# One memory layout for the prior stage and the row stage of a hybrid decoder layer

**Profile.** How to read it: one execution, slowest core, us unless ns; L and a number is a source line. 1 busy time by engine, 2 the same in 40 slices (tenths; PEclk the granted TensorE clock), 3 DMA queues, 4 the chain that set the end, 5 groups by cost and what they waited for, 6 DMA issues and landing times.

```text
span 3225.7 us, 51385 instructions; the slowest of 8 cores (3193.5 to 3225.7 us)
## 1 busy us (share of the span) xinstructions
PE 3014.3 (93%) x18611; PEld 1531.9 (47%) x18611; DVE 1385.5 (43%) x2122; ACT 951.2 (29%) x1520; POOL 89.8 (3%) x143
## 2 busy tenths in 40 slices
PE   2999998789999799899999997999999999999998
PEld 1444444345544355545445444545545454555443
DVE  1467775344310244476866844522222222222333
ACT  3568773022311344312323244211111111111111
POOL 0000000000000000000000000000000000000000
PEclk9999999899999999899999998999999999999999
DMA  8465435865452799894434327631312222135553
GB/s 214 122 187 162 130 122 114 239 161 154 133 109 40 146 171 170 175 161 64 64 54 70 54 53 172 187 61 36 61 37 56 43 41 57 37 63 110 194 209 142
DMA packets 168500, 368.71 MB, mean 114 GB/s; under 512 B 80556, under 2 KB 116300, under 8 KB 148988
## 3 DMA queue, kind: packets, MB, share of 16 engines
q1 hardware_dynamic: 116032, 240.38, 27.7%
q0 software_dynamic: 49744, 108.24, 20.3%
q10 hardware_dynamic: 2480, 16.81, 1.3%
HBM read 399.43 MB, written 121.63 MB: 162 GB/s over the span
## 4 chain that ended last, share of the span: by engine, by line
PE 84%; ACT 5%; DMA 4%; issue 3%; DVE 3%; SPq 0%; DVEq 0%; ACTq 0%; POOLq 0%
PE bank L2544 21%; PE bank L1711 11%; PE bank L2550 7%; PE bank L2687 7%; PE bank L1217 7%; PE bank L983 5%; PE bank L427 4%; PE bank L547 4%; PE bank L994 3%; PE bank L2160 2%; PE bank L975 2%; PE bank L977 2%; DMA xr<-xs 1%; ACT hr L579 1%; DMA actA<-gnr 1%
## 5 line engine op out<-in xcount | busy, mean ns | idle before, releaser
L1711 PE MATMUL bank<-hTo,ringB 128*128 128x512 bf16 x1920 | 439.4, 384 | 11.2 <-DVE zfm L1428 6.2
L2580 DVE TENSOR_TENSOR mg<-bank,sg 128x512 f32<-128x512 f32 (+2 forms) x240 | 140.5, 585 | 634.6 <-PE bank L2550 590.7
L2563 ACT ACTIVATE sg<-bank 128x512 f32<-128x512 f32 (+2 forms) x240 | 123.1, 513 | 761.6 <-PE bank L2544 761.6
L2544 PE MATMUL bank<-hTo,ringB 128*128 128x512 bf16 (+1 forms) x1536 | 328.2, 367 | 6.8 <-DVE mTs L2566 6.8
L2544 PE MATMUL bank<-hTo,ringA 128*128 128x512 bf16 (+1 forms) x1536 | 326.7, 366 | 0.0
L1711 PEld LDWEIGHTS bank<-hTo,ringB 128*128 128x128 bf16 x1920 | 187.0, 99 | 230.9 <-issue 22.6
L2544 PEld LDWEIGHTS bank<-hTo,ringB 128*128 128x128 bf16 x1536 | 150.4, 98 | 168.1 <-issue 9.4
L2544 PEld LDWEIGHTS bank<-hTo,ringA 128*128 128x128 bf16 x1536 | 149.9, 98 | 159.8
L427 PE MATMUL bank<-khr,hr 128*128 128x512 bf16 x768 | 182.5, 379 | 13.9 <-DVE G L675 9.9
L547 PE MATMUL bank<-ringA,hTr 128*128 128x512 bf16 x768 | 177.5, 385 | 0.0
L1863 DVE TENSOR_TENSOR t2s<-bank,actA 64x512 f32<-64x512 f32 x192 | 132.3, 689 | 6.0
(11 more groups left out here) (434 smaller groups left out, 4273.2 us busy)
## 6 DMA issues: line engine op xcount, KB each, us to landing
xr<-xs SPq DMA_DIRECT2D x48, 1024.0 KB, 7.3
s_s<-c SPq DMA_DIRECT2D x72, 512.0 KB, 24.2
actA<-xs SPq DMA_DIRECT2D x32, 1024.0 KB, 5.8
Zs<-stg SPq DMA_DIRECT2D x69, 256.0 KB, 3.2
ringB<-w POOLq DMA_DIRECT2D x32, 512.0 KB, 5.3
y_own<-actA ACTq DMA_DIRECT2D x15, 1024.0 KB, 3.9
ringB<-wgm POOLq DMA_DIRECT2D x8, 1536.0 KB, 11.0
ringA<-wgm POOLq DMA_DIRECT2D x8, 1536.0 KB, 10.5
```

The source lines that it names most:

```text
L1711: m_ = te.matmul(b_main[x.gi % 3][:, :], lhsT=wch[:, n % 4, c, :], rhs=hTo[:, x.tb, c, :], start=c == 0, stop=c == NCH - 1)
L2544: m_ = te.matmul(bank[n % 4][:, 0:N], lhsT=wgt[k][:, br, c, :], rhs=rhs, start=c == 0, stop=c == NCH - 1)
L2563: sg_ok.up(se.activation(out=sg[n % 3][:, 0:N], in_=bank[n % 4][:, 0:N], func=AF.Sigmoid))
L2580: d = br_ok.up(ve.tensor_tensor(out=dst[:, 0:N], in0=bank[4 + n % 4][:, 0:N], in1=sg[n % 3][:, 0:N], op=ALU.mult))
```

**Starting point.**

- time, median of 3 runs: 3230.62 us (3227.41 to 3603.67)
- the profiled execution: time, span: 3226.97 us, 3225.7 us
- spans of the 8 cores: 3193.5 to 3225.7 us
- granted TensorE clock, mean of a core: 0.976 to 0.981
- TensorE busy: 3014.3 us (93%)
- VectorE busy: 1385.5 us (43%)
- ScalarE busy: 951.2 us (29%)
- the chain that ended last: TensorE 84%, ScalarE 5%, DMA 4%, issue 3%, VectorE 3%
- HBM traffic: 162 GB/s over the span

**Task.**

```python
D_MODEL = 2048; BATCH = 2; SEQ = 8192
h = _rmsnorm(x, g_norm)
z = h @ w_in                      # all branch inputs at once
gq, gk, gv, gr, ga, sq, sk, sv, sr, mq, mr, gts = jnp.split(z, cuts, axis=-1)
log_a = jax.nn.log_sigmoid((ga @ w_alpha2 + b_alpha)) / GLA_TAU
o_a, gla_s = _gla(gq, gk, gv, log_a, s0)            # linear attention, a recurrence over all earlier rows
y_a = (_rmsnorm(o_a, g_gla_out) * jax.nn.silu(gr)) @ w_proj_a
# branch B: dilated windows of (128,1), (512,4), (2048,16) over rope(sq), rope(sk), sv
# branch C: attention into 256 memory rows
x = x + (g_a * y_a + g_b * y_b + g_c * y_c) @ w_out
```

**Change tried.** Four things. The second buffer block of the row stage (`actA`, `hTo`) is now allocated before the prior stage, and the prior stage's rows, norm scale `gB` and transposed tiles are views of it, so that the norm scale stays where the row stage wants it. The first halo group is loaded by the prior stage's queue once the group of tiles before the last is done with its place, and TensorE's fence leaves out the final state copies, for which its second projection now waits. A key's turning is put behind the next projection of either kind. The second gate block has its own buffer `wx`, in which the rotary tables and the staging tiles lie before, and `ringA` is loaded with the second GLA value weights ahead of the gate stretch.

```diff
@@ fence @@
+        def fence(sync_only=(), te_later=()):
             for eng in (te, ve, se, ge, sy):
                 for s in sigs:
+                    if eng is te and s in te_later:
+                        continue
...
@@ prior stage: places @@
+        stH = ExitStack()
+        actA = sb(stH, "actA", [128, 8, T], BF16)
+        hTo = sb(stH, "hTo", [128, 4, NCH, 512], BF16)
+        r_hl0 = [ring_sig("row_halo_landed%d" % k) for k in range(4)]
...
-            xr = sb(st, "xr", [128, 3, D], F32)
-            gB = sb(st, "gB", [128, D], F32)
-            hr = sb(st, "hr", [128, 12, D], BF16)
-            hTr = sb(st, "hTr", [128, 3, NCH, 128], BF16)
+            flat = actA[:, :, :].bitcast(F32).rearrange("p a b -> p (a b)")
+            xr = [flat[:, k * D:(k + 1) * D] for k in (0, 1, 3)]
+            gB = flat[:, 2 * D:3 * D]
+            hr = hTo[:, 0:3].rearrange("p a b c -> p (a b c)").rearrange("p (n d) -> p n d", d=D)
...
-            Gb = hr[:, 0:4, :].rearrange("p a (b w) -> p (a b) w", w=512)
+            Gb = hr[:, 8:12, :].rearrange("p a (b w) -> p (a b) w", w=512)
...
+            def hr_at(n):
+
+                return (n + 8) % 12
...
@@ prior_sync @@
                 table_store(NTAB - 1)
+                for k in range(3):
+                    sy.wait_ge(ph_st[k].sem, ph_st[k].b + ph_st[k].n)
+                sy.wait_ge(p_g.sem, p_g.b + NCH * (NP // GRP - 1))
+                for j in range(4):
+                    r_hl0[j].land(sy.dma_start(out=hTo[:, 0].rearrange("p c t -> p (c t)").rearrange(
+                        "p (j c t) -> p j c t", j=4, c=NCH)[:, j, :, :], in_=HB[j]))
...
-            fence()
+            fence(te_later=(p_so,))
             retire(0)
...
@@ row stage @@
-            csr = [sb(st, "csrow%d" % k, [128, 2, 512], F32) for k in range(2)]
-            stg = [sb(st, "stg%d" % k, [128, 512], F32) for k in range(4)]
+            wx = sb(st, "wx", [128, NCH, 512], BF16)
+            wx32 = wx[:, :, :].rearrange("p c w -> p (c w)").bitcast(F32)
+            csr = [wx32[:, k * 1024:(k + 1) * 1024].rearrange("p (a w) -> p a w", a=2) for k in range(2)]
+            stg = [wx32[:, 2048 + k * 512:2048 + (k + 1) * 512] for k in range(4)]
...
-            wGR = [(ring[1], rg_ld[1], rg_ld[1].b + at[1] + 16), (ring[0], rg_ld[0], rg_ld[0].b + at[0] + 16)]
+            wGR = [(ring[1], rg_ld[1], rg_ld[1].b + at[1] + 16), (wx, r_gr, r_gr.b + 16)]
...
+            def row_bank(x):
+
+                return bank[2 + (x.gi + 4) % 5]
...
             def value_step(r, g):
...
                                   dst=Zs[r * 128:(r + 1) * 128, g * 512:(g + 1) * 512]))
+                if pend:
+                    swap_step()
...
                 ge.wait_ge(r_mm.sem, r_mm.b + done_at["V"])
-                ring_load(0, C_GR + 512)
                 ring_load(2, C_GK)
+                for k in range(4):
+                    ge.wait_ge(r_st[k].sem, r_st[k].b + 16 * ((n_st - k + 3) // 4))
+                ge.wait_ge(r_fin.sem, r_fin.b + n_rope)
+                r_gr.land(ge.dma_start(out=wx[:], in_=w512(C_GR + 512)))
                 ring_load(3, C_GQ)
+                ring_load(0, C_GV + 512)
                 ge.wait_ge(r_mm.sem, r_mm.b + done_at["GR0"])
                 ring_load(1, C_GV)
...
             def rows_sync():
-                halo_rows_load(0)
                 tables_load(0)
                 tables_load(1)
                 halo_rows_load(1)
                 row_load(0)
-                r_g.land(sy.dma_start(out=gB2, in_=half_rows(gnr[0:1, :].to_broadcast([128, D]))))
                 row_load(1)
...
@@ rows_tensor @@
+                    if x.gi == 1:
+                        te.wait_ge(p_so.sem, p_so.b + 4)
...
@@ GLA stage @@
             def gla_gpsimd():
-                ring_load(0, C_GV + 512)
                 ge.wait_ge(sm_mm.sem, sm_mm.b + 1)
```

More of the change, by code:

```diff
@@ L179, in retire @@
             del sigs[first:]
-        def fence(sync_only=()):
+        def fence(sync_only=(), te_later=()):
             for eng in (te, ve, se, ge, sy):
                 for s in sigs:
+                    if eng is te and s in te_later:
+                        continue
                     if s.n > s.fenced and (eng is sy or s not in sync_only):
@@ L288, in build_program @@
         MEM_K, MEM_KT, MEM_V, TAB0 = 6, 7, 10, 12
+        stH = ExitStack()
+        actA = sb(stH, "actA", [128, 8, T], BF16)
+        hTo = sb(stH, "hTo", [128, 4, NCH, 512], BF16)
+        r_hl0 = [ring_sig("row_halo_landed%d" % k) for k in range(4)]
         with ExitStack() as st:
-            xr = sb(st, "xr", [128, 3, D], F32)
-            gB = sb(st, "gB", [128, D], F32)
-            hr = sb(st, "hr", [128, 12, D], BF16)
-            hTr = sb(st, "hTr", [128, 3, NCH, 128], BF16)
+            flat = actA[:, :, :].bitcast(F32).rearrange("p a b -> p (a b)")
+            xr = [flat[:, k * D:(k + 1) * D] for k in (0, 1, 3)]
+            gB = flat[:, 2 * D:3 * D]
+            hr = hTo[:, 0:3].rearrange("p a b c -> p (a b c)").rearrange("p (n d) -> p n d", d=D)
+            hTr = hTo[:, 3].rearrange("p b c -> p (b c)")[:, 0:6144].rearrange("p (k c t) -> p k c t", k=3, c=NCH)
+            dkr = hTo[:, 3].rearrange("p b c -> p (b c)")[:, 6144:8192].bitcast(F32).rearrange("p (k w) -> p k w", k=2)
             ssr = sb(st, "ssr", [128, 4, 2], F32)
@@ L301, in build_program @@
             tEr = sb(st, "tEr", [128, 512], F32)
-            dkr = sb(st, "dkr", [128, 2, 512], F32)
             wv0 = sb(st, "wv0", [128, NCH, 512], BF16)
@@ L312, in build_program @@
             ssm = sb(st, "ssm", [128, 3, 2], F32)
-            Gb = hr[:, 0:4, :].rearrange("p a (b w) -> p (a b) w", w=512)
-            wv1 = xr[:, 0:2, :].bitcast(BF16).rearrange("p a (b w) -> p (a b) w", w=512)
+            Gb = hr[:, 8:12, :].rearrange("p a (b w) -> p (a b) w", w=512)
+            wv1 = flat[:, 0:2 * D].bitcast(BF16).rearrange("p (b w) -> p b w", w=512)
             tp = [bank[0].bitcast(BF16), bank[1].bitcast(BF16)]
@@ L363, in prior_sync @@
                     if n == 1:
-                        pg_ld.land(sy.dma_start(out=gB[:], in_=gnr[0:1, :].to_broadcast([128, D])))
+                        pg_ld.land(sy.dma_start(out=gB, in_=gnr[0:1, :].to_broadcast([128, D])))
                     if n >= 3:
@@ L370, in prior_sync @@
                                                   in_=xsmp[:, :] if i == 2 else mem[i * 128:(i + 1) * 128, :]))
-                    px_ld[n % 3].land(sy.dma_start(out=xr[:, n % 3, :], in_=tile_rows(n)))
+                    px_ld[n % 3].land(sy.dma_start(out=xr[n % 3], in_=tile_rows(n)))
                     if 4 <= n < 20:
@@ L416, in prior_transposes @@
                         c = half * 8 + cc
-                        t_ = te.transpose(tp[half][:, cc * 128:(cc + 1) * 128], hr[:, n % 12, c * 128:(c + 1) * 128],
+                        t_ = te.transpose(tp[half][:, cc * 128:(cc + 1) * 128], hr[:, hr_at(n), c * 128:(c + 1) * 128],
                                           identB)
@@ L426, in prior_piece @@
                 for i in range(GRP):
-                    m_ = te.matmul(b_g[P % 2][:, :], lhsT=hr[:, (GRP * q + i) % 12, c * 128:(c + 1) * 128],
+                    m_ = te.matmul(b_g[P % 2][:, :], lhsT=hr[:, hr_at(GRP * q + i), c * 128:(c + 1) * 128],
                                    rhs=khr[:, (GRP * q + i) % 8, :], start=i == 0, stop=i == GRP - 1)
@@ L505, in mem_norm @@
                 se.wait_ge(m_ld[i].sem, m_ld[i].b + 16)
-                a = m_na.up(se.activation(out=hr[0:m, 11, :], in_=mrows[i][0:m, :], func=AF.Square,
+                a = m_na.up(se.activation(out=hr[0:m, hr_at(11), :], in_=mrows[i][0:m, :], func=AF.Square,
                                           accum_out=ssm[0:m, i, 0:1]))
@@ L578, in prior_norm @@
                     se.wait_ge(p_h.sem, p_h.b + n - 3)
-                a = p_na.up(se.activation(out=hr[:, n % 12, :], in_=xr[:, n % 3, :], func=AF.Square,
+                a = p_na.up(se.activation(out=hr[:, hr_at(n), :], in_=xr[n % 3], func=AF.Square,
                                           accum_out=ssr[:, n % 4, 0:1]))
@@ L656, in prior_h @@
                 ve.wait_ge(p_rs.sem, p_rs.b + n + 1)
-                p_h.up(ve.scalar_tensor_tensor(out=hr[:, n % 12, :], in0=xr[:, n % 3, :], scalar=ssr[:, n % 4, 1:2],
-                                               in1=gB[:], op0=ALU.mult, op1=ALU.mult))
+                p_h.up(ve.scalar_tensor_tensor(out=hr[:, hr_at(n), :], in0=xr[n % 3], scalar=ssr[:, n % 4, 1:2],
+                                               in1=gB, op0=ALU.mult, op1=ALU.mult))
             def prior_khat(n):
@@ L709, in build_program @@
             prior_vector()
-            fence()
+            fence(te_later=(p_so,))
             retire(0)
-        stH = ExitStack()
-        actA = sb(stH, "actA", [128, 8, T], BF16)
-        hTo = sb(stH, "hTo", [128, 4, NCH, 512], BF16)
         stW = ExitStack()
@@ L743, in build_program @@
```

(15 more changed lines are left out.)

**Forecast.** TensorE was taken to set the pace, busy 3014.3 of 3225.7 us; four waits of 50.8 us plus some 5 us of restarts made 56 at most, 54 kept, giving 3176 us, between 3166 and 3192 us.

**After the run.** Change in run time: -0.46%.

The changed kernel took 3210.57 us in the median of 15 executions against 3230.62 us before; the ratio is 0.9954 with an interval of 0.9936 to 0.9972. It is faster, by about 15 to 20 us, where 54 us were forecast.

A forecast was written before the change was run, and what follows sets the result against it.

The forecast's parts named there:

- four waits of TensorE: Row stage start, staging copy, key borders and GLA: 8.3 + 12.3 + 16.3 + 13.9 = 50.8 us of idle time removed.
- restarts at a low clock: After the first, second and last waits: matmuls at a lower clock, some 5 us on top of the waits.
- The norm scale stays: Row stage: 12.3 us wait for VectorE's staging copy, itself behind the norm scale's load, goes because the load is gone.
- Own place for the second gate block: GLA: 13.88 us wait for second value weights goes, as they have the whole gate stretch to land.
- First halo group early: Row stage start: 8.3 us wait goes; group issued beside last prior matmuls, and TensorE no longer waits for final state copies.
- Keys turned one projection later: Row stage, three borders from value to key projections: 16.3 us of waits go, last key turned after one value projection.
- VectorE as the next limit: Row stage: VectorE stays close to full while rows and keys are mixed, so 54 us kept of 56.
- Nothing behind GLA changes: After GLA: the prediction names no gain or loss there; its four places lie in the row stage and GLA.
- The clock: Whole kernel: only restarts at a lower clock were counted, some 5 us gained; no longer fall of the clock was named.
- The rival of the prediction: Early halo load crosses weight loads, gate buffer waits for last stores; new waits eat the gain, 3235 us; no separate chance.

The follow-up runs named there:

- the loads spread: Changed kernel with six key staging tiles, own row tiles 2 and 3 loaded later, three weight loads at 18th, 24th, 28th projection; 3191.42 us, ratio 0.9894.

**Why the prediction was wrong.**

The prediction added up four waits of TensorE, 50.8 us, and 5 us for restarts at a low clock, kept 54 us of them, and gave 3176 us. The changed kernel took 3210.6 us on the chip of the result. Below, the row stretch is the time from the first halo projection to the first window value of a core's own rows, in the median of the eight cores unless a core is named.

- **The norm scale stays (12.3 us and a restart): right.** With the keys turned as before and all else changed, the row stretch took 173.7 us at full clock against 187.0 us in the kernel before, 13.3 us less; on core 1, whose wait was 12.3 us, it fell from 189.0 to 173.7 us. The prediction called the norm scale's load, 30.29 us, the latest transfer of that start. That is a misreading: a store of values issued 2.5 us after it, at 569.00 us on the same core, took 32.2 us. So the lateness was not that load's alone, and taking it away did not take away late transfers.
- **Own place for the second gate block (13.88 us and 2 us of restart): right.** Core 1, the slowest before, spent 291.0 us in GLA before and 275.0 us after; all cores now need 275.0. In the median of the cores it is 11.2 us, as the wait was 3.6 to 15.9 us over the cores.
- **First halo group early (8.3 us): mis-sized.** 4.7 us of the wait stayed on all cores. The halo had landed: from 550 to 555 us the DMA engines of core 1 were busy 0.01, and its first projection came at 557.3 us. What is left looks like TensorE's own passage through the many waits of its fence (inferred, not tested by itself); "TensorE no longer waits" counted all of it as a wait for the load. The row stage starts 2 us earlier in the median.
- **Keys turned one projection later (16.3 us): the step that failed most.** The three waits went, and at full clock one of 9 to 12 us came, for the store of a turned key, with a restart. The row stretch shortened by 20.6 us in all (187.0 to 166.4) where scale and keys together promised some 30; the keys alone gave 173.7 - 166.4 = 7.3 us. The sum treated the waits as idle time of TensorE alone; they were also time in which halo, weights, rows, tables and stores came through. Core 1 by windows (busy us of TensorE, its weight loads, VectorE, ScalarE and GpSimd, granted clock, share of the DMA engines, GB/s), before,

```profile
560.00:600.00 40.00, 24.95 (x102) 10.59 (x103) 2.97 (x5) 1.19 (x2) 0.53 (x1) 0.80 1.00 275
600.00:640.00 40.00, 31.56 (x139) 13.73 (x138) 20.36 (x26) 5.97 (x10) 0.53 (x1) 0.91 0.84 229
```

  and in the changed kernel the share is 0.99 and 1.00 in the same two windows. (Of the three waits for keys before, which ended at 628, 661 and 695 us, two lie in windows with a share of 0.84 and 0.85, the third in one with 0.42.) In the changed kernel a store of 128 KB landed 28.3 us after its issue, behind loads that SyncE had issued before it. With six staging tiles in place of three the wait for a key store became one of 4 to 14 us for a halo group, with the loads spread as well it became a wait for a table, and the row stretch stayed at 164 to 165 us each time. So late transfers hold it, whichever is waited for first. Whether their amount, their order or the one queue does it stays open: a longer pause at the start, which gave them 9 us more, left the row stretch at 167.0 us, and no run put the key stores on another queue.
- **VectorE as the next limit (2 us kept back): wrong.** On core 1 it was busy for 71 us of the 180 from 560 to 740 us before and for 84 after, not "close to full". What came next were transfers.
- **Nothing behind GLA changes: missed by 6 us.** From GLA's sample projections to the window stage the cores need 24.7 to 25.2 us in the median and needed 18.9 (20.4 to 23.7 in the seven variants). The excess lies where TensorE runs 256 matmuls of four columns: 7.3 us in the median of the cores before, 13.6 in a later execution of the changed kernel. On core 7 there the chain of waits reads:

```profile
1304.98 1.39 PE bank L1251 x55
1306.36 2.75 issue
1309.11 3.55 PE bank L1251 x128
1312.66 5.67 issue
1318.34 1.47 PE bank L1251 x50
```

  TensorE stands still for 8.4 us and no releaser is seen. Before, core 1 ran these 256 matmuls with 0.4 us of such a hole, and the longest on any core was 2.5 us. The trace points at late instructions: in four profiled executions (one before, three of the changed kernel) there are 40 holes of over 0.4 us in these matmuls, and each ends 0.9 to 1.9 us after the end of a packet of 16 KB in the queue that the profile calls instruction. The DMA engines were busy 0.69 to 0.96 in the stretch after and 0.47 to 0.75 before. No run tested it.
- **The clock: left out, 12 us.** The prediction counted on full clock once the waits were gone, and gave no reason for it. On the chip of the result 12 of the 13 executions compared had a pair of cores whose mean clock was about 0.974 or less; they took 3209.7 us in the median, the one without it 3197.2 us. In the profiled one, cores 2, 3, 6 and 7 were granted 0.81, between TensorE's two levels of 1.2 and 2.4 GHz, for 160 us from the start of the row stage; 64 matmuls took 16.98 us and not 13.98, and the row stretch 179.7 us and not 169 to 170. The rival of the prediction, new waits of the early halo load and of the new gate buffer that eat all of the gain, was of the right kind but in neither place: the wait came at the key stores, and it ate about a third of what the row stage promised.

**The main cause of the outcome.** The kernel got faster because TensorE no longer waits for the norm scale (13 us) nor for the second GLA value weights (16 us on the slowest core before). It got faster by 30 us and not 54 where the clock held (ratio 0.9905, 0.9892 to 0.9918, on a chip where no pair fell), mainly because the row stage then runs into late transfers: the turning of keys gave 7.3 us of 16.3. The 9 us lost there, some 5 us of the first wait that stayed, and the 6 us behind GLA make about 20 of the 21 us between the forecast and an execution at full clock (3197 us). It got faster by only 15 to 20 us on the chip of the result, because there a pair of cores is granted 0.81 for 160 us in most executions, and the slowest core sets the time. That the keys gave 7.3 us and that the clock fell is shown; what makes the clock fall, what of the transfers holds the row stage, and the holes behind GLA stay open.

**What to carry to other kernels.**

A wait that is taken away gives its time only if nothing else was using it: look at the DMA share of the same window before adding the waits up, and where it is near 1 (here 1.00 and 0.84), count on a part of them. When a longer staging queue removes one wait and another of nearly the same length appears, the queue was not the cause. With all cores busy, read the granted clock of every core and not only the slowest one's waits, and repeat the comparison on a second chip before believing in a trigger.

**What the runs showed of the hardware.**

- The level of 0.81 came on pairs of neighbouring cores, 2 and 3, or 6 and 7 (and 4 and 5, by their mean clock only), while the rest of the same die stood at 1.00 but for restarts, and it ended after 160 us although the work went on. The six stretches of the first profile after, four in the row stage and two in the window stage, lasted 162 to 163 us each, at a granted clock that the trace gives as 0.8125. The Trainium skill, "TensorE: Matmul & The Clock Gate", in the section "Seeing it yourself", describes a peak-current limiter that takes the whole die to 13/16 of its clock, 1.95 GHz, and holds it while the load lasts. By the level the trace agrees: 0.8125 is 13/16, and 13.98 us for 64 matmuls against 16.98 is 0.82. In reach and length it differs, and the measurement decides: later in this same execution all eight cores worked at 1.00, core 3 without a break,

```profile
2400.00:2800.00 400.00, 400.00 (x2293) 206.40 (x2291) 105.25 (x186) 54.98 (x107) 7.40 (x14) 1.00 0.24 48
```

- A stretch at 0.81 hides waits. The four cores that had it in the first profile show no wait for a key store in the row stage, the other four one of 12.2 to 14.5 us; the list of waits of the slowest core alone would have shown nothing but a full TensorE.
- A store of 128 KB took 28.31 us and a load of 256 KB 46.83 us from issue to landing, in windows with a DMA share near 1.00. In the kernel before, the five key stores from 560 to 640 us on core 1 landed in 2.7 us in the median. On every core of the first profile after, the transfers that SyncE issued from 555 to 640 us (34 to 36 a core) landed in the order of their issue, so that a small store waits for the large loads ahead of it.
